# One decoder step on one core: which engine copies the dense products out of PSUM beside the sample's sparse attention

**Profiler page.** One profiled execution on the slowest core, in us unless ns is written; L12 is line 12 of the kernel. 1 busy time (PEld: TensorE's weight loads), 2 busy tenths in 40 slices (PEclk: granted clock), 3 DMA queues, 4 the chain that ended last, 5 costly groups with the idle time before them and its releaser, 6 DMA issues. The chain is left out here.

```text
span 2984.8 us, 42427 instructions
## 1 busy us (share of the span) xinstructions
PE 2825.6 (95%) x15048; PEld 1967.7 (66%) x15048; DVE 1309.1 (44%) x2971; ACT 616.8 (21%) x1521; POOL 486.1 (16%) x355
## 2 busy tenths in 40 slices
PE   8999999998999999899999799999899999999998
PEld 5777777766666655566666566555688888874443
DVE  3111123232642597265665344234566666661321
ACT  2111000001322244244444211244200000010010
POOL 1200100002420344100000100011233333320011
PEclk9999999999999999999999899899899999999999
DMA  7544264435992643531111553300234343405020
GB/s 198 132 87 92 61 195 128 133 102 163 267 275 87 181 153 110 185 90 42 44 37 51 181 165 130 127 29 29 80 118 147 105 145 107 147 16 171 2 85 28
DMA packets 343544, 345.07 MB, mean 116 GB/s; under 512 B 61001, under 2 KB 310025, under 8 KB 341982
## 3 DMA queue, kind: packets, MB, share of 16 engines
q1 hardware_dynamic: 298706, 259.32, 30.1%
q10 hardware_dynamic: 44662, 83.46, 8.6%
HBM read 289.37 MB, written 110.01 MB: 134 GB/s over the span
## 5 line engine op out<-in xcount | busy, mean ns | idle before, releaser
L294 PE MATMUL d_ps<-d_w,mixer_u_T 128*128 128x288 f32 (+2 forms) x2048 | 585.2, 434 | 18.4 <-PEq L145 10.3
L294 PEld LDWEIGHTS d_ps<-d_w,mixer_u_T 128*128 128x128 f32 x2048 | 384.2, 195 | 160.9 <-issue 39.4
L298 PE MATMUL d_ps<-mixer_u_T,d_w 128*128 128x352 f32 x1152 | 397.6, 480 | 20.8 <-DVE d_ob L318 11.3
L298 PEld LDWEIGHTS d_ps<-mixer_u_T,d_w 128*128 128x128 f32 x1152 | 207.3, 194 | 126.9 <-issue 38.1
L3390 PE MATMUL ffn_ps<-ffn_T,up_up_w 128*128 128x264 f32 x704 | 163.8, 386 | 0.0
L318 DVE COPY d_ob<-d_ps 128x288 f32<-128x288 f32 (+3 forms) x144 | 66.4, 462 | 218.0 <-PE d_ps L294 169.7
L3390 PE MATMUL ffn_ps<-up_u_T,ffn_S 128*128 128x264 f32 x672 | 156.4, 386 | 0.0
L3074 PE MATMUL down_Y<-down_w,feed_g_T 128*128 128x512 f32 x352 | 151.9, 593 | 0.0
L3390 PEld LDWEIGHTS ffn_ps<-ffn_T,up_up_w 128*128 128x128 f32 x704 | 133.8, 190 | 22.9
L3390 PE MATMUL ffn_ps<-up_u_T,up_up_w 128*128 128x264 f32 x640 | 145.7, 386 | 0.0
L2882 PE MATMUL mix_B<-gates_o_T,mix_wb 128*128 128x352 f32 x480 | 144.8, 465 | 0.0
(11 more groups left out here) (535 smaller groups left out, 3876.7 us busy)
## 6 DMA issues: line engine op xcount, KB each, us to landing
out_dil_sample<-cache_dil_w ACTq DMA_DIRECT2D x10, 3264.0 KB
up_up_w<-ffn_w_up SPq DMA_DIRECT2D x44, 512.0 KB, 6.0
cmp_rows<-cache_nsa_kv SPq DMA_DIRECT2D x128, 128.0 KB
graw<-d_ob SPq DMA_DIRECT2D x72, 176.0 KB
mix_gate<-graw SPq DMA_DIRECT2D x24, 528.0 KB, 6.1
dils_qb<-proj SPq DMA_DIRECT2D x24, 512.0 KB, 6.7
d_w<-w_in SPq DMA_DIRECT2D x24, 512.0 KB, 6.4
ssd_x<-proj SPq DMA_DIRECT2D x29, 384.0 KB, 4.6
```

What stands on the lines that cost most here:

```text
L294: mm = pe.matmul(bank(u)[0:rows, 0:cols], self.u_T[:, k, r0:r0 + rows], self.view(i)[:, k, :], start=(k == 0), stop=(k == DK - 1))
L298: mm = pe.matmul(bank(u)[:, 0:cols], self.view(i)[:, k, x, :], self.u_T[:, k, c * third:(c + 1) * third], start=(k == 0), stop=(k == DK - 1))
```

**Timings so far.**

| what | value |
| --- | --- |
| profiled execution | 2986.59 us, span 2984.8 us |
| busy over the span: PE / DVE / ACT | 95% / 44% / 21% |
| the stage, 362 to 702 us: PE / DVE / ACT busy | 322.0 / 93.3 / 8.1 us |
| PE busy in 395 to 445 us of it | 50.00 of 50.00 us, granted clock 1.00 |
| dense copies in the stage (VectorE) | 72, 30.9 us busy, 431 ns each |
| ScalarE's dense copies in the whole kernel | 72, median 433 ns |

**Reference program.**

```python
u = rms_norm(x, lp['norm_g'][0])
nq, nkv, ngate, sz, sxbc, sdt, dqkv, mg = split_in(u @ lp['w_in'])
# sample group: cached pages and the new rows, compressed / selected / sliding branches
glob = jnp.concatenate([st['nsa_pages'].reshape(B, past_len, 4, NSA_KVH, DH), kv_a[:, :, :4]], axis=1)
o_w = attn_core(q_a[:, None], buf[:, None, :, 0], buf[:, None, :, 1], dist[None, None], valid[None, None], slopes_a)[0][:, 0]
o_c, o_s = nsa_global(q_a, pos, glob, lp['nsa_pe'], lp['nsa_cmp_w1'], lp['nsa_cmp_w2'], slopes_a)
```

**Patch.** The dense lane of this stage names the sides (even and odd units) that ScalarE copies. Before it named none, so VectorE copied all 72 units; now it names both, so ScalarE copies all of them. Nothing else differs.

```diff
             with Stage(nc, "nsas") as own:
-                together(nc, (dense.lane(72, (), settle=False), 0, 1),
+                together(nc, (dense.lane(72, (0, 1), settle=False), 0, 1),
                          (nsa_sample_lane(nc, own, ins, proj, kc_T, vc, o_cmp, o_sel, o_win, ident), 0.01, 0.97))
```

**Predicted.** The prediction took the stage as bound by TensorE, busy for 322 of 340 us. Its terms, 27.5 + 10.5 + 1.5 + 4 - 3 = 40.5 us on 2987, gave 3027 us, range 3012 to 3038.

**After the run.** The edit cost 1.2% of the run time.

The kernel takes 3020.74 us after the change (median of 4 runs, 3016.15 to 3025.24) against 2987.62 us before (median of 4): a ratio of 1.0122, with a 95% interval of 1.0100 to 1.0144. It is slower by some 30 to 43 us.

The account below looks back on a forecast made before the run.

Parts of the forecast that it names:

- ScalarE has room by its busy time: In this stage, ScalarE had 8 us of work before and gains some 31 us of copies, but copies queue behind DMA issues.
- The first burst: Loads at the stage's start, to about 402 us: TensorE stands from about 375 us until unit 1 is copied, 27.5 us lost.
- strongest way to no loss: Issues at the stage's start, slow only from full queues, drain as fast as waiting TensorE needs; all waits hidden, 2984 us.
- The second burst: Stores in mid-stage, 528.95 to 544.95 us: TensorE works till about 535 us, then waits for a copy at 545.4: 10.5 us lost.
- The end of the stage: The last 12 stores delay the stage's last copy by about 1.5 us.
- A slower clock after each stall: After each of two stalls matmuls run slower for a while, about 2 us each, 4 us in the sum.
- What the change takes away: TensorE's 5.6 us wait for VectorE in this stage goes; 3 us credited, since ScalarE now waits for the selection before its exponential.

**Why the prediction was right.**

The cause of the slowdown is this: ScalarE carries out its instructions in order, and among them are two bursts of DMA issues in this stage, 28.1 us of loads at its start and 15.7 us of stores in its middle. The copy that follows each burst comes late; TensorE has two PSUM banks, works on for two units, and stands for 21.8 and 10.95 us, less the 5.6 us that it no longer waits for VectorE. With only the two copies behind the bursts given to ScalarE and 70 of 72 left to VectorE, TensorE stood 32.0 us and the kernel was 1.0138 times as long as before; with 43 copies on ScalarE, all clear of the bursts, it did not stand at all at a copy and the kernel took 0.9977 of the time before. With all 72 copies on ScalarE and only the bursts cut up, waits of 13.3 us were left and the kernel took 1.0029 of the time before.

Forecast were 3027 us in a range of 3012 to 3038, slower with a chance of 0.93. Measured were 3020.74 us. Term by term:

- ScalarE has room by its busy time, but its order counts. This holds: it was busy for 35 of 368 us of the stage and was still the one waited for.
- The first burst, 27.5 us of stall expected, measured 21.8 us: the one large term, and 5.7 us too high. Three things in it were off. The burst lasted 28.1 us and not the 34.9 that were carried over from the kernel before. It began 7.7 us after the start of the stage and not 4.8. And TensorE stopped 14.4 us after that start and not some 13. The last two have mainly one reason: the forecast spread the time of 94 matmul records evenly over them, 4.35 us for each unit, but the first unit of the stage is slower. It took 6.7 us, and it had taken as much before:

```profile
368.79 0.46 DVE L318 COPY d_ob<-d_ps 128x288 f32<-128x288 f32 x1 [9.07 <-PE d_ps L294]
```

  This is VectorE's copy of unit 0 in the kernel before, 6.7 us after the stage's first matmul at 362.07 us. In the first 5 us of the stage the granted clock was 0.50, the lower of TensorE's two levels (1.2 GHz), in both kernels; TensorE had been idle for 2.8 us just before.
- The duration of that burst was taken as a property of the DMAs. It depends on what else runs: in the kernels in which TensorE stood behind the burst it took 28.1, 29.7 and 31.6 us, and in those in which TensorE worked on beside it 34.9, 34.0 and 33.9. The timeline of SyncE after shows what stands still with TensorE:

```profile
380.27 4.78 SPq L2135 DMA_DIRECT2D nsas_k_raw<-cache_nsa_kv  x5
403.71 0.33 SPq L251 DMA_DIRECT2D proj<-d_ob  x1
```

  SyncE issues page loads too, and its next instruction is the store of the held unit: it issued nothing from 385.05 to 403.71 us. In the first 38 us of the stage it had issued 24 page loads before, and 13 after in 37 us. Over ScalarE's burst the DMA engines were busy for 0.61 of the time before and for 0.53 after. That the missing transfers are what made ScalarE's issues shorter is likely, but no run isolated it. It is also the direction of the forecast's strongest way to no loss, issues that drain as fast as a waiting TensorE needs; but 28.1 us of burst were left, and the stall with them.
- The second burst, 10.5 us expected, measured 10.95 us.
- The end of the stage, 1.5 us expected for the last copy behind 12 stores: TensorE's idle time there went from 7.5 to 7.9 us, 0.4 us. The stores ended 5.5 us after TensorE's last matmul in both kernels, so the stage's end came behind them before as well, and only the last two copies (0.5 us) were new behind them.
- A slower clock after each stall, 4 us expected: it came. The granted clock was 0.50 for some 3 us behind the first stall and for 5 us behind the second (there 4 records took 2.29 us, 0.57 each, where 0.26 is usual). Added up in slices of 1 us, as TensorE's busy time times what the granted clock lacked of 1, this is 1.5 and 2.6 us. But the kernel before had such stretches as well, one of them behind the longer of the two waits for VectorE that are gone:

```profile
646.39 5.84 PE L294 MATMUL d_ps<-d_w,mixer_u_T 128*128 128x288 f32 x16 [4.01 <-DVE d_ob L318]
```

  By the same sum this one cost 1.7 us, and the two behind the waits for pages 4.7 us, of which 1.5 us were left after. So over the stage it is 9.0 us before and 8.2 us after, and 4.8 us in the kernel with 43 copies on ScalarE. That is why the stage less the waits for copies came out the same, 335.7 against 335.3 us, and why it was 331.3 us with 43 copies. Whether the change has to do with the smaller part behind the waits for pages is not shown.
- What the change takes away, 5.6 us of waits for VectorE, of which 3 were credited: all of it went, with the 1.7 us of slow clock behind it. In its place came one wait of 0.6 us for ScalarE's exponential.

So the mechanism was right, and the sizes mostly were not: the first burst was 5.7 us too high, the last copy 1.1, the clock about 4 as a net term (what the waits of before had cost in clock was not set against it), the credit 2.6 us too low. All four err towards a larger loss. They give 27.6 us in the stage by the profile, where 40.5 were forecast, and the kernel lost 33 us by the medians and 36 us by the ratio. So 5 to 9 us lie outside the stage, where the forecast had nothing: that 3027 us came within 7 us of the measured time is in part luck, though the stage's 27.6 us alone, on 2987, would still be inside the range. In the two profiled executions 11 us lie outside, 5.4 before the stage, where both kernels run the same instructions, and 5.8 behind it. The rest of the execution, without this stage, took between 2639.6 and 2655.1 us over the profiled kernels of this study, with 2643.5 us in the one with two copies on ScalarE, so differences of this size come and go; whether part of it is systematic after the change stays open.

**What to carry to other kernels.**

An engine with 2% of its time busy can be the wrong place for a copy that another engine waits for, if the same engine issues DMAs, as ScalarE was here for two copies of 72: look for the longest unbroken stretch of issue rows in its timeline, take away the time that the buffers bridge, and the rest is stall. Move the few copies behind such a stretch, or the issues, and not the whole lane; leave some room after it too, because the loads that were due meanwhile come first. And a stretch of DMA issues that was measured beside busy engines can be shorter where the change makes them stand still: here 28.1 us for 34.9. Where a forecast adds what each new wait costs in clock, it should also take off what the old waits had cost in it.

**What had not been expected of the hardware.**

The time for which an engine is held by issuing a DMA is no constant. The two pairs of loads of query rows that took 6.03 and 4.90 us of ScalarE's time in the kernel before took 3.93 and 2.84 us after the change, with the same shapes; over these two pairs the DMA engines were busy for 0.81 of the time before and for 0.45 after. The eight page loads ahead of them took 7.88 and 7.91 us, the same, with the DMA engines busy for 0.38 and 0.63 of the time. The 24 stores took 16.0 and 15.7 us.

The Trainium skill says in "DMA: Bandwidth & Descriptors", section "Issuing engines are not separate DMA queues", that the time to initiate a DMA is usually small relative to the DMA itself. No run here sets one issue against its transfer; but a burst of 31 issues held ScalarE for 28.1 us after the change and one of 24 for 15.7 us, and the copies behind these two bursts brought all 32.8 us for which TensorE waited for ScalarE's copies.
